# Sums of scores with x in other banks, and the feed-forward product turned by VectorE

### What does this kernel compute?

```python
proj = x @ w_in[l]
dq, dk, dv, iq, ik, iw, hq, hf, hi, hg = jnp.split(proj, pts, axis=-1)
a = _dsa_attention(dq, dk, dv, iq, ik, iw)       # 8 heads; each query keeps 128 keys by an index score
o = _hgrn2(hq, hf, hi, lb)                       # 4 heads, gated linear recurrence: o = A @ (x @ W_hi)
...
mix = jnp.concatenate([a, r.astype(x.dtype)], axis=-1) @ w_out[l]
x = _layer_norm(ALPHA * x + mix, ln1_g[l], ln1_b[l])
ff = (jax.nn.silu(x @ w_gate[l]) * (x @ w_up[l])) @ w_down[l]
x = _layer_norm(ALPHA * x + ff, ln2_g[l], ln2_b[l])
```

### What does the change do?

The four units `y` get banks 4, 5, 4, 0 in place of 1, 0, 1, 0: the first two wait until VectorE has read the logits of pairs 0 and 1 out of these banks, the third until the first was copied out, the fourth for the last copy of the attention's values. On ScalarE the rounding of the second slab of x (`split_hi(6)`) and the copies of the values change place in the list; on VectorE `split_lo(6)` goes ahead of the normalization. In the feed-forward TensorE's turns, their banks and ScalarE's copies go; VectorE turns each chunk in eight instructions of 32x32 blocks, straight into `hT`. A block's turn leaves the columns of a chunk in another order over the partitions, and the rows of the down weights are laid out on the host to match.

```diff
 DV_BANK = (1, 2, 3, 0)
 
 
+Y_BANK = (4, 5, 4, 0)
+
+
 SUM_BANK = ((5, 1), (5, 6))
-HIDDEN_BANK = (4, 7)
 
 FIRST = [(0, 1), (1, 2), (2, 3), (3, 4), (4, 6), (6, 8)]
 X_BY_DVE = 4
...
 
     rows = {"in": w_in[0].reshape(KT, P, -1), "out": w_out[0].reshape(KT, P, -1), "gate": w_gate[0].reshape(KT, P, -1),
             "up": w_up[0].reshape(KT, P, -1), "down": w_down[0].reshape(FT, P, -1)}
+    rows["down"] = np.concatenate([rows["down"].reshape(FF, -1)[c:c + w].reshape(4, w // P, 32, -1).transpose(1, 0, 2, 3).reshape(w, -1)
+                                   for c, w in CHUNKS]).reshape(FT, P, -1)
     made = {"in": [], "ik": [], "out": [], "ffn": [], "down": []}
 
     def beside(a, b):
...
         sums_open, seeded, sum_half, ln_step, ln_norm = (sem(s) for s in ("sums_open", "seeded", "sum_half", "ln_step", "ln_norm"))
         stats_done, stats_spread = sem("stats_done"), sem("stats_spread")
         x1T_ps, x1T_act, x1T_dve, x1_step = sem("x1T_ps"), sem("x1T_act"), sem("x1T_dve"), sem("x1_step")
-        silu_done, h_done, h_ps, hT_out = (sem(s) for s in ("silu_done", "h_done", "h_ps", "hT_out"))
+        silu_done, h_done, hT_out = (sem(s) for s in ("silu_done", "h_done", "hT_out"))
         last_step, stored = sem("last_step"), sem("stored")
 
         block = ctx.enter_context(nc.Block())
...
         def unit_bank(j):
 
             kind = UNITS[j][2]
-            return IK_BANK if kind == "ik" else DV_BANK[OF_KIND[kind].index(j)] if kind == "dv" else j % 2
+            at = OF_KIND[kind].index(j)
+            return IK_BANK if kind == "ik" else DV_BANK[at] if kind == "dv" else Y_BANK[at] if kind == "y" else j % 2
 
         def level_home(l):
 
...
                 pe.wait_ge(lo_done, k + 1)
                 if kind == "dk":
                     pe.wait_ge(hf_out, HG)
-                if kind == "y":
-                    pe.wait_ge(unit_out, (OF_KIND["dv"][0], OF_KIND["dv"][3], j - 2, j - 2)[OF_KIND["y"].index(j)] + 1)
+                if kind == "y" and OF_KIND["y"].index(j) < 2:
+
+                    pe.wait_ge(masked, OF_KIND["y"].index(j) + 1)
+                elif kind == "y":
+
+                    pe.wait_ge(unit_out, (OF_KIND["y"][0], OF_KIND["dv"][3])[u] + 1)
                 elif j >= 2:
                     pe.wait_ge(unit_out, j - 1)
                 hi, lo = w_hi[:, k % 2, :], ring_lo[s][:]
...
                     for part in range(2):
                         for i in range(TILES):
                             c = slice(i * 512 + (2 * u + part) * P, i * 512 + (2 * u + part + 1) * P)
-                            last = three(ps[:, j % 2, 256 * part:256 * part + 256], hi[:, c], lo[:, c],
+                            last = three(ps[:, unit_bank(j), 256 * part:256 * part + 256], hi[:, c], lo[:, c],
                                          AT_hi[:, i, :], AT_lo[:, i, :], i == 0, i == TILES - 1)
                 elif kind == "ik":
 
...
                         pe.wait_ge(x1T_dve, i + 1)
                     beside(c % 2, m, CHUNKS[c][1], [x1T[:, kt, :] for kt in tiles], i == 0, i == len(slabs_of) - 1)
 
-            def turn_hidden(c):
-                pe.wait_ge(h_done, c + 1)
-
-                if c >= 2:
-                    pe.wait_ge(hT_out, c - 1)
-                for b in range(CHUNKS[c][1] // P):
-                    last = turn(ps[:, HIDDEN_BANK[c % 2], OWN * b:OWN * (b + 1)], h_n[OWN:P, c % 2, b * P:(b + 1) * P],
-                                ident[OWN:P, OWN:P])
-                last.then_inc(h_ps, 1)
-
             for c in range(len(CHUNKS)):
                 ffn(c)
-                if c:
-                    turn_hidden(c - 1)
-                else:
+                if c == 0:
                     open_sums(1)
 
             for q in range(NDOWN):
                 if q == 0:
                     pe.wait_ge(seeded, 2)
-                if q == 1:
-                    turn_hidden(len(CHUNKS) - 1)
                 pe.wait_ge(hT_out, (2 * q + 1) // 4 + 1)
                 sums(1, DOWN0 + q, [hT[:, f, :] for f in (2 * q, 2 * q + 1)], q == NDOWN - 1)
 
...
             act.wait_ge(A_step, 1 + NL)
             cp(AT_hi[:], AT[:].rearrange("p i h t -> p i (h t)")).then_inc(A_hi_done, 1)
             split_hi(5)
+            split_hi(6)
             act.wait_ge(mask_ready, 2)
             cp(gone[OWN:P, :], gone[0:OWN, :]).then_inc(mask_spread, 1)
             exps(0)
             exps(1)
             exps(2)
             exps(3)
+            for i in range(4):
+                out_of(dv[i])
             load_table(ACT.Sqrt)
-            for i in range(3):
-                out_of(dv[i])
-            split_hi(6)
-            out_of(dv[3])
             for i in range(4):
                 out_of(y[i])
             turned_p(0)
...
                     act.wait_ge(h_done, c - 1)
                 nc.scalar.activation(silu_n[OWN:P, c % 2, 0:w], ps[0:OWN, c % 2, 0:w], ACT.Silu).then_inc(silu_done, 1)
 
-            def hidden_out(c):
-                f, nb = CHUNKS[c][0] // P, CHUNKS[c][1] // P
-                act.wait_ge(h_ps, c + 1)
-                cp(hT[:, f:f + nb, :].rearrange("p f q -> p (f q)"), ps[:, HIDDEN_BANK[c % 2], 0:OWN * nb]).then_inc(hT_out, 1)
-
             for c in range(len(CHUNKS)):
                 silu(c)
-                if c:
-                    hidden_out(c - 1)
                 if c == 1:
                     seed()
-            hidden_out(len(CHUNKS) - 1)
             load_table(ACT.Sqrt)
             spread_stats(1)
             root(1)
...
                 V.tensor_tensor_reduce(out=probs[:, g, :], in0=ps[:, 4 + g, :], in1=probs[:, g, :], scale=-1.0,
                                        scalar=3.0e38, op0=ALU.add, op1=ALU.min, accum_out=nmax[:, g:g + 1]
                                        ).then_inc(masked, 1)
+            split_lo(6)
             for g in range(PAIRS):
                 dve.wait_ge(exp_done, g + 1)
                 V.reciprocal(rinv[:, g:g + 1], rsum[:, g:g + 1]).then_inc(rinv_done, 1)
                 dve.wait_ge(rinv_done, g + 1)
                 V.tensor_scalar(probs[:, g, :], probs[:, g, :], rinv[:, g:g + 1], None, ALU.mult).then_inc(normed, 1)
-            split_lo(6)
             dve.wait_ge(sums_open, 2)
             dve.wait_ge(res_loaded, 16)
             for part in range(2):
...
                 dve.wait_ge(silu_done, c + 1)
 
                 if c >= 2:
-                    dve.wait_ge(h_ps, c - 1)
+                    dve.wait_ge(hT_out, c - 1)
                 V.tensor_tensor(h_n[OWN:P, c % 2, 0:w], ps[OWN:P, c % 2, 0:w], silu_n[OWN:P, c % 2, 0:w], ALU.mult
                                 ).then_inc(h_done, 1)
+
+                dve.wait_ge(h_done, c + 1)
+                f, nb = CHUNKS[c][0] // P, w // P
+                for q in range(4):
+                    for i in range(2):
+                        ins = V.transpose(out=hT[32 * q:32 * (q + 1), f:f + nb, 32 * i:32 * (i + 1)],
+                                          in_=h_n[OWN + 32 * i:OWN + 32 * (i + 1), c % 2, 32 * nb * q:32 * nb * (q + 1)])
+                ins.then_inc(hT_out, 1)
 
             moments_of(1)
             dve.wait_ge(par_loaded, 16)
```

### What does the profiler show before the change?

One profiled execution on the slowest core, in us unless ns is written; L12 is line 12 of the kernel. 1 busy time (PEld: TensorE's weight loads), 2 busy tenths in 40 slices (PEclk: granted clock), 3 DMA queues, 4 the chain that ended last, 5 costly groups with the idle time before them and its releaser, 6 DMA issues.

```text
span 202.2 us, 3120 instructions; the slowest of 8 cores (198.8 to 202.2 us)
## 1 busy us (share of the span) xinstructions
PE 190.4 (94%) x1270; PEld 128.0 (63%) x1270; DVE 94.7 (47%) x181; ACT 70.3 (35%) x117; POOL 45.6 (23%) x72
## 2 busy tenths in 40 slices
PE   6899999989999999999949999999999999999990
PEld 6688886358736888858839998663333333566650
DVE  3665901698979999999954012060101100100015
ACT  2227453665377651245294234041111110140000
POOL 7400599404304999200000000013000000000000
PEclk9999999999999999999996999999999999999999
DMA  6999999999999999999999999999999999999201
GB/s 141 259 319 312 344 332 367 269 355 344 342 345 340 345 337 356 313 299 328 332 316 326 331 340 329 339 342 342 344 352 347 358 339 345 321 301 355 102 0 52
DMA packets 9454, 61.98 MB, mean 306 GB/s; under 512 B 1184, under 2 KB 1440, under 8 KB 2272
## 3 DMA queue, kind: packets, MB, share of 16 engines
q1 hardware_dynamic: 9296, 61.66, 91.6%
q10 hardware_dynamic: 144, 0.13, 0.2%
HBM read 61.52 MB, written 0.26 MB: 305 GB/s over the span
## 4 chain that ended last, share of the span: by engine, by line
PE 66%; DVE 22%; ACT 4%; issue 3%; DMA 3%; DVEq 0%; ACTq 0%
PE ps L550 19%; PE ps L702 13%; PE ps L453 5%; DVE score L1165 5%; PE ps L454 5%; PE ps L455 5%; DVE top L1163 5%; DVE ring_lo L1033 4%; PE ps L530 4%; PE ps L531 4%; PE ps L524 3%; DMA first_raw<-in_first 3%; ACT w_hi L806 2%; PE ps L639 2%; DVE acc L1118 1%
## 5 line engine op out<-in xcount | busy, mean ns | idle before, releaser
L550 PE MATMUL ps<-ring,x1T 128*64 128x512 f32 (+1 forms) x120 | 23.8, 538 | 0.1
L1252 DVE TENSOR_TENSOR h_n<-ps,silu_n 64x512 f32<-64x512 f32 (+1 forms) x6 | 3.9, 650 | 37.2 <-ACT silu_n L1000 37.2
L550 PE MATMUL ps<-more,x1T 128*64 128x512 f32 x72 | 16.6, 596 | 0.0
L550 PEld LDWEIGHTS ps<-ring,x1T 128*64 128x64 f32 x120 | 8.3, 137 | 13.0 <-issue 11.4
L1033 DVE TENSOR_TENSOR ring_lo<-ring,w_hi 128x2048 fp32r<-128x2048 f32 x6 | 13.7, 2286 | 4.8 <-ACT w_hi L806 4.7
L1000 ACT ACTIVATE silu_n<-ps 64x512 f32<-64x512 f32 (+1 forms) x6 | 3.3, 553 | 34.8 <-PE ps L550 34.8
L550 PE MATMUL ps<-ring,xo 128*64 128x512 f32 x64 | 14.2, 595 | 0.0
L1222 DVE BATCH_NORM_STATS2 stats<-ps 128x6 f32<-128x256 f32 x4 | 1.7, 432 | 25.8 <-PE ps L702 25.8
L453 PE MATMUL ps<-xT_hi,w_hi 128*128 128x512 f32 x32 | 12.9, 402 | 0.9 <-DVE ring_lo L1033 0.9
L1355 POOL TENSOR_TENSOR x<-x1n,norms 128x512 f32<-128x512 f32 x1 | 1.3, 1273 | 53.9 <-DVE x1n L1237 53.9
L453 PE MATMUL ps<-w_hi,xT_hi 128*128 128x512 f32 x32 | 12.7, 396 | 0.0
(11 more groups left out here) (189 smaller groups left out, 372.5 us busy)
## 6 DMA issues: line engine op xcount, KB each, us to landing
ring<-in_w_in SPq DMA_DIRECT2D x14, 1024.0 KB, 29.4
ring<-in_w_ffn SPq DMA_DIRECT2D x13, 1024.0 KB, 18.8
more<-in_w_ffn SPq DMA_DIRECT2D x9, 1024.0 KB, 14.8
more<-in_w_down SPq DMA_DIRECT2D x6, 1024.0 KB, 29.6
ring<-in_w_down SPq DMA_DIRECT2D x5, 1024.0 KB, 23.1
ring<-in_w_out SPq DMA_DIRECT2D x4, 1024.0 KB, 23.9
first_raw<-in_first SPq DMA_DIRECT2D x4, 512.0 KB, 7.6
first_raw<-in_first SPq DMA_DIRECT2D x2, 1024.0 KB, 13.8
```

The source lines that it names most:

```text
L550: last = mm(ps[OWN * half:OWN * (half + 1), o_bank, 0:cols], stationary, raw(n)[:, (2 * kk + half) * cols:(2 * kk + half + 1) * cols], sta ...
```

### What were the times without the change?

| what | value |
|---|---|
| time, median of 3 runs | 203.52 us |
| the profiled execution, span of its slowest core | 202.2 us |
| spans of the eight cores | 198.8 to 202.2 us |
| TensorE busy | 190.4 us (94%) |
| VectorE busy | 94.7 us (47%) |
| ScalarE busy | 70.3 us (35%) |
| granted TensorE clock, 40 slices | 9 tenths or more in all but one slice, 6 tenths in the slice of 106 to 111 us |
| DMA | 61.98 MB, mean 306 GB/s |

### What was expected?

TensorE was taken to bound the kernel at both changed places. A loss of 3.6 us at the sums less 2.15 us from the feed-forward turns gave +1.5 us, so 205.0 us, range 204.0 to 207.0.

### What happened to the run time?

Change in run time: +0.59%.

The changed kernel takes 205.09 us, median of 5 runs (204.87 to 205.41); the kernel before took 203.52 us beside it (5 runs, 203.20 to 204.09). The ratio is 1.0059, with an interval of 1.0035 to 1.0084: slower by 0.7 to 1.7 us.

The account below looks back on a forecast made before the run.

Parts of the forecast that it names:

- the mask copy is held up, and the first sum with it: Before the sums of scores: ScalarE's second rounding delays the mask copy to 104.7; first sum starts at 108.2, not 104.7.
- the third sum then waits for its bank to be copied out by ScalarE, and the fourth ends 3.1 to 4 us late: At the sums: the third's bank is emptied at 115.2; the four end at 121 to 122 rather than 117.9 us.
- unpriced "more": At the sums: they end later still if the longer idle stretch keeps the clock low for longer; no size given.
- taking the turns from TensorE gives 2.15 us: Feed-forward: TensorE's 22 turns go; the chain holds four at 0.39 us, so 22 are worth about 2.15 us.
- VectorE would cause no new wait: Feed-forward: VectorE has nothing else between its products, and a chunk of 512 columns lasts 7 us.
- the chain runs through TensorE all the way but for the one idle stretch: Value product's end to feed-forward's end: the chain stays on TensorE except 2.65 us idle from 102.05 us.
- 3.6 - 2.15 = 1.5: Whole kernel: +3.6 us at the sums less 2.15 us from the feed-forward turns gives +1.5 us.
- 198.7 us: Strongest way to the other side: mask copy not held up, the 2.65 us idle goes too; faster had chance 0.04.

Follow-up runs that it names:

- the feed-forward part alone: Kernel before with VectorE turning the feed-forward product in blocks and down rows reordered to match, sums of scores as before: 200.78 us, one run.
- the sums' part alone: Kernel before with the change's banks, waits and ScalarE and VectorE order around the sums, feed-forward turned by TensorE: 207.67 and 208.16 us, ratio 1.0162.

### Why was the prediction right in sign and size, and which of its terms were off?

The main cause first. The kernel is slower because the change costs TensorE more around the sums of scores with x (4.3 us between the slowest cores, 4.7 on the average core) than the turns of the feed-forward product give back (3.1 us). The cost comes from one move: ScalarE's rounding of the second slab of x now stands ahead of the copy of the attention's mask. The rounding writes the buffer that the value product reads to its end, so it could start only at 101.56 us; the mask copy came at 103.49 instead of 94.07, VectorE's bias instructions behind it, and TensorE stood idle for 6.26 us ahead of the first sum of scores instead of 2.65. With the rounding alone moved behind the exponentials, and every new bank and wait kept, the idle time fell to 0.62 us, the fourth sum ended 12.3 us after the value product instead of 20.2, and the kernel took 201.23 and 202.27 us instead of 205.09.

That the mask copy is held up, and the first sum with it: right. The prediction put the first sum 3.5 us later against the end of the value product; it was 3.6.

That the third sum then waits for its bank to be copied out by ScalarE, and the fourth ends 3.1 to 4 us late: the mechanism was wrong and the size a little low. ScalarE had emptied the bank by 114.52 us, close to where the prediction had it, but the second sum ran until 115.9, so there was nothing to wait for. The first two sums took 8.2 us on the slowest core, and the prediction had up to 6.6 for two. The difference is the clock, whose longer low stretch the prediction left as an unpriced "more". It was at its lower level (the granted clock of the eight cores was 0.50 to 0.59 in the stretch from 105 to 110 us), and on the slowest core about 22 products went at 0.213 us each in place of 0.120. The bank's wait exists, but only where ScalarE's list is late and TensorE isn't: with the rounding between the mask copy and the exponentials the first sum was on time and the third waited 4.5 us.

Here the average over cores says more than the slowest one, as the clock falls on some cores and not on others. Two cores of the kernel before, in stretches of 5 us (busy time of each engine, then the granted clock, the DMA's share and its rate):

```profile
core 0: us, PE busy (x) PEld busy (x) DVE busy (x) ACT busy (x) POOL busy (x), PEclk, DMA share, GB/s
105.00:110.00 5.00, 5.00 (x35) 5.00 (x35) 2.29 (x1) 1.72 (x3) 0.00 (x0) 0.77 1.00 352
110.00:115.00 5.00, 5.00 (x44) 5.00 (x43) 0.00 (x0) 1.19 (x2) 0.00 (x0) 1.00 0.99 334
...
core 1: us, PE busy (x) PEld busy (x) DVE busy (x) ACT busy (x) POOL busy (x), PEclk, DMA share, GB/s
105.00:110.00 5.00, 4.84 (x41) 4.66 (x40) 2.29 (x1) 2.33 (x4) 0.00 (x0) 1.00 1.02 326
110.00:115.00 5.00, 5.00 (x44) 5.00 (x43) 0.00 (x0) 1.14 (x2) 0.00 (x0) 1.00 1.01 318
```

and one of the changed kernel:

```profile
core 1: us, PE busy (x) PEld busy (x) DVE busy (x) ACT busy (x) POOL busy (x), PEclk, DMA share, GB/s
105.00:110.00 5.00, 2.80 (x13) 2.83 (x14) 4.97 (x12) 2.87 (x9) 0.00 (x0) 0.50 1.02 342
110.00:115.00 5.00, 5.00 (x42) 5.00 (x42) 3.37 (x9) 4.31 (x9) 0.00 (x0) 0.96 1.01 324
```

Before, TensorE stood idle for 2.61 to 2.65 us on every core, and the clock then fell on four of the eight (0, 2, 3 and 7, where the four sums took 13.1 to 13.2 us) and not on the others (12.1 us). After 6.26 us it was low on all eight (13.2 to 14.2 us). With the rounding behind the exponentials, where TensorE's only wait at the sums was of some 0.6 us, it was 1.00 on all eight. The mean time of the four sums goes from 12.66 to 13.77: 1.1 us. So the sums' stretch lost 3.6 + 1.1 = 4.7 us on the average core, and 4.3 between the two slowest.

The Trainium skill states on the page "TensorE: Matmul & The Clock Gate" (section "HAM oscillation — how this bites in real kernels") that a wait of TensorE that is long enough throttles the clock again, so that the work behind it starts cold. The trace agrees for the 6.26 us: on every core the products behind it went at 0.213 us each from the start. In the kernel before, the slowest core's products started at 0.120 us and fell to 0.213 only at 106.37 us, 1.7 us after the idle time had ended (start, length, what):

```profile
106.24 0.13 PE ps L455
106.37 0.21 PE ps L453
```

That taking the turns from TensorE gives 2.15 us: too low, it gave 3.1. From the first product of the feed-forward to the end of the down product the chain of the kernel before has

```profile
136.35 7.09 PE ps L550 x32
...
143.86 7.02 PE ps L550 x32
...
177.49 1.88 PE ps L702 x16
179.37 0.26 PE ps L784 x2
179.63 17.44 PE ps L702 x160
```

These are 60.74 us, to 197.09. In the changed kernel they are 57.64: from 140.09 the first 32 products as before, then 160 in one run of 31.07 us, then the down product's 176 in 19.02, to 197.73. The prediction's term counted the turns themselves (22 of them, 0.39 us for four). The products beside them became shorter too: a chunk's 32 products took 7.02 us with turns between the chunks and 6.87 without (from the end of one chunk to the end of the next), the first down slab 1.88 and then 1.73. Six visits to the turns thus cost some 0.9 us beyond the turns. That VectorE would cause no new wait: right, it turns a chunk in 2.5 us of its 6.9.

That the chain runs through TensorE all the way but for the one idle stretch: not quite. At the normalization ahead of the feed-forward it runs through VectorE and ScalarE (133.16 to 136.35 us before, 136.91 to 140.09 after). These 3.2 us are the same in both kernels and leave the sum as it is.

The sum: 4.7 - 3.1 = 1.6 us on the average core, 4.3 - 3.1 = 1.2 between the slowest; the medians differ by 1.57, with an interval of 0.7 to 1.7. The prediction had 3.6 - 2.15 = 1.5. Both terms were short by about 1 us, and the errors cancelled; the good agreement of the total is partly luck. The two parts alone bear the signs out: with the feed-forward part alone the kernel took 200.78 us, with the sums' part alone 207.67 and 208.16, against 203.38 to 204.99 of the kernel before.

The forecast named 198.7 us as what the kernel would reach if the mask copy weren't held up. That number was too hopeful: with the rounding behind the exponentials, where the mask copy isn't held up, 197.3 us was expected and 201.23 and 202.27 were measured. Both numbers left the DMA out. The page of the kernel before shows the DMA busy for 9 tenths or more of almost every slice. In the kernel before and in the changed one TensorE waits for no slab of the down product. With the feed-forward part alone, which brings TensorE 3.1 us forward, it waited 0.2 to 0.5 us for the last slab on three of the eight cores; with the turns gone and the rounding behind the exponentials, which brings it another 3.5 us forward at the sums, it waited 1.1 to 4.9 us for the last slabs, by the core.

### What carries over to other kernels?

When an instruction moves up in an engine's list, look for the wait that it carries: everything behind it now waits too, even work for another stage whose input has been ready for 10 us. To price an idle stretch of TensorE add the clock behind it, and look at all cores, since the same gap brought the clock down on some and not on others. And before a forecast of a gain on a busy engine, see how far the DMA runs ahead: here a gain of 3.1 us was enough for the last load to come late on three of the eight cores, and of a gain of 6.6 us the waits for the loads took 1.1 to 4.9 back, by the core.

### What did the runs show of the hardware?

Small turns between two runs of wide products cost TensorE more than their own 0.39 us: about 0.15 us per visit showed up in the products beside them. VectorE's block turn of 32 partitions by 128 float32 took 0.30 us, and eight of them, one after another, turned a chunk of 64 by 512 in 2.5 us. The Trainium skill says on the page "VectorE: DVE Perf Modes" (section "The three transpose paths") that VectorE turns each 32x32 block by itself and not the whole; the change fits that: the blocks leave a chunk's columns in another order over the partitions, and the rows of the down weights were laid out on the host to match. In the trace that cost no time: a slab of the down product takes 1.74 us before (160 products in 17.44 us) and 1.73 after.
